# An exponentiated bias bank kept in DRAM, and the context scores of head 0 inside the projection stage

## The chip, the cores and the metric

The kernel runs as one program on the 8 cores of one Trainium2 chip. Four cores work on context tokens, four on latent tokens; all run the same instructions on their own data. The metric is the device time of the slowest core in microseconds.

## The reference

One inference step of a trunk of two layers. In every layer three head groups read the same normed input: a pooling mixer, a Hyena long convolution whose implicit filters go through an FFT, and a 2-D neighbourhood attention with eight heads of 64. Their outputs are joined, projected, and followed by an MLP. What the change touches is the attention of the latent tokens, one softmax over grid neighbours and all context keys:

```
s_nb  = einsum(q, k_neighbours) * scale + bias       # bias from rel_bias, masked by -inf
s_ctx = einsum(q, k_ctx) * scale                     # 256 context keys
p = softmax(concatenate([s_nb, s_ctx]))
o = p_nb @ v_neighbours + p_ctx @ v_ctx
```

The bias depends on the layer, the head and the place in the grid only, not on the tokens. On the cores with context tokens the same code runs with a bank that leaves the tokens of one sequence only.

## The kernel before, in words

**Scheduling.** The order on each engine is the order of the code. A small class `Sched` puts waits in: `S.op` (L105) and `S.dma` (L115) take names of what an instruction reads and writes, and wait for the last writer and, for a write, for all readers of each name. A name is a whole buffer or one part of it, as the code gives it. DMAs are issued from two queues, SP (`"sp"`) and POOL (`"pool"`), each with eight semaphores in turn; a DMA waits for the eighth before it on its queue. `S.barrier` (L127) makes every engine wait for all others and for all DMAs.

**Stages.** `prologue(l)` for both layers, then the input transposes, then per layer: norm, pooling, attention for heads 0 to 3 (`attn_phase(l, 0)`) and 4 to 7 (`attn_phase(l, 1)`), Hyena, norm, MLP. Each ends with a barrier.

**Prologue.** It works out the layer's adaLN vectors and the spectra of the Hyena filters. The adaLN part is a generator (`adaln_steps`, L315) that is stepped in between (`ada_step`, L358): each step multiplies one slab of `w_mod` and loads another (`wm`, 1 MB, on POOL's queue). The last part of the prologue is the filter loop (L481 to 500, called so in what follows): for each of 32 filters, 16 matmuls with a tile `fw` of the DFT table (512 KB from SP's queue, six buffers), a copy to `kst` on ACT (two buffers, two PSUM banks), and a store of `kst` to `khat` in DRAM on POOL's queue (256 KB). All those stores write the one name `khat`. After every second filter the adaLN generator is stepped once.

**Attention phase.** At its start the bias bank of the phase's first head is loaded into `ebt0` (960 KB, L696), with the weights of the output projection and the context keys `KcT` and values `Vc`. The QKV stage (L818 to 825) goes over 16 tiles of 128 tokens: `stage_mm(i + 1)` projects the next tile on PE, `stage_ew(i)` norms Q and K (ACT copies `qkf`, `vf`, `Vaug`; DVE squares and sums; ACT Ln and Exp for the root `rs`; DVE products), `stage_tr(i - 1)` transposes the tile before through the one bank `psT`, from where DVE copies `QT` (L298) and ACT scales `KT` (L814). Then ACT takes the Exp of `ebt0` in place (L826), and a barrier follows.

The heads come next. `head_ctx_steps` (L870) holds a head's context part: for heads 1 to 3 the load of its bank into the other `ebt` buffer, its Exp on ACT (L879), and eight pairs of a score matmul (L884, one bank `psG0`) and an Exp into `PTc` (L888). For head 0 all pairs run at once ahead of the loop; those of the next head are stepped inside the loop of this one, one step per key tile from the fourth on. The loop over 16 key tiles `j` computes scores for all query tiles that see it (L913, two banks `psS`), their Exp into `PT` (L924), and for query tiles that are complete a product with the bank on DVE (L930; a product is due where the reference adds a bias) and, one `j` later, the product with V on PE (L948, seven matmuls), a reciprocal and a scaling on DVE (L952, L954). `PTc` lies behind a mark (`markB`) from which memory is used anew after the QKV stage.

Of the kernel before, what the change touches and what calls it, by code (L numbers as in the profile page):

```python
# [7 lines left out]
BF16 = mybir.dt.bfloat16  # L8
ALU = mybir.AluOpType
AF = mybir.ActivationFunctionType  # L10
# [4 lines left out]
NT = 2048  # L15
# [189 lines left out]
def build_nc(stop=None, debug=False):  # L205
    nc = bass.Bass("TRN2", target_bir_lowering=False)
# [32 lines left out]
    k_out = nc.dram_tensor("kout", [2, NT, 512], F32, kind="ExternalOutput").ap()  # L239
    v_out = nc.dram_tensor("vout", [2, NT, 512], F32, kind="ExternalOutput").ap()  # L240
    khat = nc.dram_tensor("khat", [2, 32, 128, 512], F32, kind="Internal").ap()

    S = Sched(nc)
    A = Arena(nc)
# [63 lines left out]
    def prologue(l):  # L308
# [6 lines left out]
        def adaln_steps():  # L315
# [37 lines left out]
                    reads=["small"], writes=["nw"])  # L353
            yield

        ada = adaln_steps()

        def ada_step():  # L358
            try:
                next(ada)  # L360
            except StopIteration:
                pass
# [94 lines left out]
        for t in range(16):  # L457
# [10 lines left out]
                writes=["a_t"])  # L468
# [12 lines left out]
        for j in range(32):  # L481
            fw = ring[j % NR]
            fn_ = f"fw{j % NR}"
            bank, bname = BANKS[j % 2]
            src, sname = (a_t, "a_t") if j < 16 else (d_t, "d_t")

            def mm(e, fw=fw, bank=bank, src=src):
                ins = None
                for s_ in range(16):
                    ins = e.matmul(bank, lhsT=fw[:, s_, :], rhs=src[:, s_, :], start=(s_ == 0),  # L490
                                   stop=(s_ == 15))
                return ins
            S.op("pe", mm, reads=[fn_, sname], writes=[bname])
            if j + NR < 32:
                load_fw(j + NR)
            ks = kst[j % 2]
            copy_op("act", ks[:, :], bank, [bname], [f"kst{j % 2}"])
            S.dma("pool", khat[l, j], ks[:, :], reads=[f"kst{j % 2}"], writes=["khat"])
            if j % 2 == 1:
                ada_step()  # L500
        for _ in range(20):
            ada_step()
        S.barrier()

    for l in range(2):
# [83 lines left out]
    def wout_load(l, row0, nk):  # L589
        wo = A.s("wo", [128, nk, D], BF16)  # L590
        load_w(wo[:, :, :], w_out[l], (row0, row0 + nk * 128), (0, D), "wo")
        return wo
# [90 lines left out]
    def attn_phase(l, hh):  # L683
# [8 lines left out]
        gprod = A.s("gprod", [128, 1], F32)  # L692
        gkrow = A.s("gkrow", [128, 256], F32)
        wo_pre = wout_load(l, 512 + hh * 256, 2)
        ebt = [A.s(f"ebt{i}", [128, 30, 128], BF16) for i in range(2)]
        S.dma("sp", ebt[0][:, :, :], bias_d[l, hh * 4].rearrange("p (a k) -> p a k", a=30),  # L696
              writes=["ebt0"])
        markB = A.mark()
        wqkv = WN
# [39 lines left out]
        def stage_mm(i):  # L739
            ts_ = slice(i * 128, (i + 1) * 128)  # L740
            bqk, nqk = BANKS[0] if i % 2 == 0 else BANKS[3]
            bv, nv = BANKS[1] if i % 2 == 0 else BANKS[4]

            def mmqk(e):
                ins = None
                for k in range(8):
                    ins = e.matmul(bqk, lhsT=hT[:, k, ts_], rhs=wqkv[:, k, 0:512], start=(k == 0),
                                   stop=(k == 7))
                return ins
            S.op("pe", mmqk, reads=[f"hT{i // 4}", "wnext"], writes=[nqk])  # L750

            def mmv(e):
                ins = None
                for k in range(8):
                    ins = e.matmul(bv[:, 0:256], lhsT=hT[:, k, ts_], rhs=wqkv[:, k, 512:768],
                                   start=(k == 0), stop=(k == 7))
                return ins
            S.op("pe", mmv, reads=[f"hT{i // 4}", "wnext"], writes=[nv])
# [41 lines left out]
        def stage_tr(i):  # L800
            ts_ = slice(i * 128, (i + 1) * 128)
            qkb = qkb_l[i % 3]
            Nqb = f"qkb{i % 3}"

            def trq(e):
                ins = None
                for c4 in range(4):
                    ins = e.transpose(out=psT[:, c4 * 128:(c4 + 1) * 128],
                                      in_=qkb[:, c4 * 128:(c4 + 1) * 128], identity=identb[:, :])
                return ins  # L810
            S.op("pe", trq, reads=[Nqb, "identb"], writes=["psT"])
            copy_op("dve", QT[:, :, ts_], psT[:, 0:256].rearrange("p (c t) -> p c t", c=2), ["psT"],
                    [f"QT{i}"])
            S.op("act", lambda e: e.activation(  # L814
                out=KT[:, :, ts_], in_=psT[:, 256:512].rearrange("p (c t) -> p c t", c=2),
                func=AF.Identity, scale=gprod[:, 0:1]), reads=["psT", "gprod"], writes=[f"KT{i}"])

        stage_mm(0)  # L818
        for i in range(16):
            if i + 1 < 16:  # L820
                stage_mm(i + 1)
            stage_ew(i)
            if i >= 1:
                stage_tr(i - 1)
        stage_tr(15)
        S.op("act", lambda e: e.activation(out=ebt[0][:, :, :], in_=ebt[0][:, :, :], func=AF.Exp),  # L826
             reads=["ebt0"], writes=["ebt0"])
        S.barrier()

        A.reset(markB)  # L830
# [2 lines left out]
        else:  # L833
            prefetch("hyena", l)
        PT = A.s("PT", [128, 16, 5, 128], BF16)
        PTc = [A.s(f"PTc{i}", [128, 2, NT], BF16) for i in range(2)]
        rcp = [A.s(f"rcp{i}", [128, 1], F32) for i in range(2)]
        psS = [(psS0, ["psS0.0", "psS0.1"]), (psS1, ["psS1.0", "psS1.1"])]
        psOs = [(psO, "psO"), (psG1, "psG1")]
# [27 lines left out]

        pvn = [0]

        def head_ctx_steps(hl):  # L870
            h = hh * 4 + hl
            c, hp = hl // 2, hl % 2
            pr = slice(hp * 64, (hp + 1) * 64)
            eb, ebn = ebt[hl % 2], f"ebt{hl % 2}"
            ptc, ptcn = PTc[hl % 2], f"PTc{hl % 2}"
            if hl > 0:
                S.dma("sp", eb[:, :, :], bias_d[l, h].rearrange("p (a k) -> p a k", a=30), writes=[ebn])
                yield
                S.op("act", lambda e: e.activation(out=eb[:, :, :], in_=eb[:, :, :], func=AF.Exp),  # L879
                     reads=[ebn], writes=[ebn])  # L880
                yield
            for t in range(2):
                for b_ in range(4):
                    S.op("pe", lambda e: e.matmul(  # L884
                        psG0[:, :], lhsT=KcT[pr, c, t * 128:(t + 1) * 128],
                        rhs=QT[pr, c, b_ * 512:(b_ + 1) * 512], start=True, stop=True),
                        reads=["KcT"] + [f"QT{i}" for i in range(b_ * 4, b_ * 4 + 4)], writes=["psG0"])
                    S.op("act", lambda e: e.activation(  # L888
                        out=ptc[:, t, b_ * 512:(b_ + 1) * 512], in_=psG0[:, :], func=AF.Exp, scale=0.125),
                        reads=["psG0"], writes=[f"{ptcn}.{b_}"])  # L890
                    yield

        g0 = head_ctx_steps(0)
        for _ in g0:
            pass
        for hl in range(4):
            h = hh * 4 + hl
            c, hp = hl // 2, hl % 2
# [580 lines left out]
```

How the kernel before makes its waits and increments, by code:

```python
    def _emit_waits(self, waiter, deps, self_n=None):  # L79
        h = self.eng[waiter]
        best = {}
        for tok in deps:
            if tok[0] == "c" and tok[1] == waiter:
                if waiter == "pe":
                    continue
                if self_n is not None and tok[2] < self_n - 2:
                    continue
            key, sem, val = self._tok_wait(tok)
            if self.known[waiter].get(key, 0) >= val:
                continue
            if key not in best or best[key][1] < val:
                best[key] = (sem, val)
        for key, (sem, val) in best.items():
            h.wait_ge(sem, val)
            self.known[waiter][key] = val
# [31 lines left out]
    def barrier(self):  # L127
        toks = []
        for e in ("pe", "act", "dve", "pool"):
            if self.cnt[e] > 0:
                toks.append(("c", e, self.cnt[e]))
        for q in ("sp", "pool"):
            for m in range(max(0, self.dcnt[q] - self.NDMA_SEM), self.dcnt[q]):
                toks.append(("d", q, m))
        for w in ("pe", "act", "dve", "pool", "sp"):
            h = self.eng[w]
            for tok in toks:
                if tok[0] == "c" and tok[1] == w:
                    continue
                key, sem, val = self._tok_wait(tok)
                if self.known[w].get(key, 0) >= val:
                    continue
                h.wait_ge(sem, val)
                self.known[w][key] = val
        self.last_w.clear()
        self.readers.clear()
```

## Time and profile before

| | us |
|---|---|
| median of 2 runs | 3957.15 |
| lowest, highest | 3898.52, 4015.78 |
| the profiled execution, its own time | 3928.31 |
| its span, first to last instruction of the slowest core (core 1) | 3926.8 |
| spans of the other cores | 3866.6 to 3921.6 |
| mean granted TensorE clock of core 1 (share of full speed) | 0.803 |

All rows below are of core 1 in the profiled execution, with times in us from the span's start. PE is TensorE, DVE VectorE, ACT ScalarE, POOL GpSimd, SP SyncE; PEld is TensorE's loading of weights. A row of a timeline gives the start, the duration, the engine, the line of the kernel, the operation, the tile written and those read, the shape and the number of instructions merged in the row; in brackets the engine's idle time before it and what ended it. A DMA's row on a timeline is its issue, not its transfer.

### The profile page before, as it was taken

To read this page: it belongs to the slowest core of one execution; us is meant where nothing else is said; L and a number is where in the kernel's file an instruction comes from. 1 tells how busy PE (TensorE), PEld (TensorE's weight loads), DVE (VectorE), ACT (ScalarE), POOL (GpSimd) and SP (SyncE) were. 2 spreads that over 40 slices of the span, in tenths; PEclk is the share of its full clock that TensorE was granted. 3 is DMA by queue.
4 is the path that set the end of the run, shared out by engine and by line. 5 is a ranking of instruction groups with operands and counts; after the bars stand their busy time and mean duration, and the time that the engine had idled before them with its cause. 6 is when DMAs were issued, how large, how long until landed. Compare 5 with 4: busy or idle time off the path is not lost.

```text
span 3926.8 us, 47066 instructions; the slowest of 8 cores (3866.6 to 3926.8 us)
## 1 busy us (share of the span) xinstructions
PE 2830.2 (72%) x14960; PEld 1342.8 (34%) x14960; DVE 1313.3 (33%) x2572; ACT 979.1 (25%) x1733; POOL 513.3 (13%) x584
## 2 busy tenths in 40 slices
PE   3484376566657767786999956566676868599998
PEld 0131133332223243532444433223224453244444
DVE  3402401553444531232222245354353122322113
ACT  1111112436246300005111152533631000411110
POOL 0010010000000011203332200000001121222330
PEclk9995596785675779887999978567578989699898
DMA  6366274222020058552333022202104766222212
GB/s 130 76 195 136 49 203 139 39 62 48 21 68 21 6 179 252 199 153 33 49 43 43 1 39 54 56 5 59 47 6 144 246 196 197 33 44 33 33 22 86
DMA packets 196687, 338.21 MB, mean 86 GB/s; under 512 B 16542, under 2 KB 125854, under 8 KB 195870
## 3 DMA queue, kind: packets, MB, share of 16 engines
q1 hardware_dynamic: 111008, 242.58, 19.1%
q0 software_dynamic: 85440, 92.62, 14.7%
q8 instruction: 128, 2.10, 0.2%
q14 instruction: 111, 0.91, 0.1%
HBM read 369.03 MB, written 41.94 MB: 105 GB/s over the span
## 4 chain that ended last, share of the span: by engine, by line
PE 43%; DMA 17%; DVE 15%; issue 12%; ACT 9%; SPq 2%; POOL 1%; DVEq 1%; ACTq 0%; POOLq 0%
DMA kb<-khat 7%; DMA khat<-kst 6%; PE psG L1211 6%; PE psG L1233 6%; PE psS L1147 3%; PE psO L1233 3%; PE psS L1233 3%; PE psO L1211 3%; PE psS L1211 3%; PE psG L1012 2%; DVE PT L930 2%; ACT PT L924 2%; SPq L123 2%; DVE tmpn L573 1%; DVE xT L611 1%
## 5 line engine op out<-in xcount | busy, mean ns | idle before, releaser
L1237 DVE SCALAR_TENSOR_TENSOR xT<-psG,modv,xT 128x512 f32<-128x512 f32 x128 | 96.2, 751 | 608.5 <-PE psG L1233 608.5
L1218 POOL TENSOR_TENSOR act<-rl 128x512 bf16<-128x512 bf16 x256 | 266.0, 1039 | 201.1 <-ACT rl L1215 201.1
L1233 PE MATMUL psG<-act,wr 128*128 128x512 bf16 x1024 | 243.3, 393 | 0.0
L924 ACT ACTIVATE PT<-psS 128x384 bf16<-128x384 f32 (+4 forms) x384 | 198.6, 526 | 122.1 <-PE psS L913 76.1
L1211 PE MATMUL psG<-hT,wr 128*128 128x512 bf16 x896 | 211.5, 391 | 0.0
L913 PE MATMUL psS<-QT,KT 64*128 64x512 bf16 (+1 forms) x448 | 175.2, 485 | 44.1 <-ACT PT L924 42.1
L490 PE MATMUL psG<-a_t,fw 128*128 128x512 bf16 x512 | 128.7, 414 | 107.4 <-DVE a_t L466 76.0
L1215 ACT ACTIVATE rl<-psG 128x512 bf16<-128x512 f32 x128 | 76.5, 598 | 507.8 <-PE psG L1211 506.4
L1147 PE MATMUL psS<-ivr,Yf 128*128 128x512 bf16 x640 | 166.4, 390 | 18.6 <-POOL Yf L1129 18.0
L930 DVE TENSOR_TENSOR PT<-PT,ebt 128x640 bf16<-128x640 bf16 x256 | 118.5, 484 | 138.6 <-ACT PT L924 138.6
L1104 PE MATMUL psG<-zt,fwr 128*128 128x256 bf16 x1024 | 132.5, 293 | 38.8 <-DVE tt L1120 15.6
L543 ACT ACTIVATE hT<-xT 128x512 bf16<-128x512 f32 x64 | 39.8, 628 | 454.5 <-DVE xT L611 354.1
L1233 PEld LDWEIGHTS psG<-act,wr 128*128 128x128 bf16 x1024 | 102.9, 100 | 129.7 <-issue 37.7
L555 PE MATMUL psG<-hT,onesm 128*128 128x512 bf16 x128 | 52.7, 586 | 126.7 <-DVE hT L547 126.7
L1211 PEld LDWEIGHTS psG<-hT,wr 128*128 128x128 bf16 x896 | 89.7, 100 | 112.4 <-issue 28.8
L1233 PE MATMUL psO<-act,wr 128*128 128x512 bf16 x512 | 127.8, 395 | 0.0
L1104 PEld LDWEIGHTS psG<-zt,fwr 128*128 128x128 bf16 x1024 | 105.8, 105 | 64.3 <-issue 45.3
L1233 PE MATMUL psS<-act,wr 128*128 128x512 bf16 x512 | 127.5, 394 | 0.0
L123 POOL DMA_DIRECT2D wo<-w_out x8 | 5.6, 706 | 912.9 <-DVE xT L611 526.4
L1104 PE MATMUL psO<-zt,fwr 128*128 128x256 bf16 x512 | 76.5, 314 | 60.3 <-DVE tt L1120 36.5
L490 PE MATMUL psG<-d_t,fw 128*128 128x512 bf16 x512 | 112.3, 379 | 9.2 <-ACT kst L296 9.2
L296 ACT COPY kst<-psG 128x512 f32<-128x512 f32 x64 | 37.6, 587 | 316.2 <-DMA khat<-kst 208.5
(224 smaller groups left out, 4664.1 us busy)
## 6 DMA issues: line engine op xcount, KB each, us to landing
fwr<-fwd SPq DMA_DIRECT2D x128, 512.0 KB, 4.7
ivr<-inv SPq DMA_DIRECT2D x256, 256.0 KB, 4.9
fw<-fwd SPq DMA_DIRECT2D x64, 512.0 KB, 4.7
wm<-w_mod POOLq DMA_DIRECT2D x24, 1024.0 KB, 12.4
khat<-kst POOLq DMA_DIRECT2D x64, 256.0 KB, 3.0
kb<-khat SPq DMA_DIRECT2D x128, 128.0 KB, 4.7
wr<-w_down POOLq DMA_DIRECT2D x16, 1024.0 KB, 9.9
ebt<-biasbank SPq DMA_DIRECT2D x16, 960.0 KB, 5.1
```

The lines of the kernel that those rows point to most:

```text
L123: self.eng[q].dma_start(out=out, in_=in_).then_inc(self.dsem[q][r], 16)
L490: ins = e.matmul(bank, lhsT=fw[:, s_, :], rhs=src[:, s_, :], start=(s_ == 0), stop=(s_ == 15))
L913: ins = e.matmul(pS[:, c0:c1], lhsT=KT[pr, c, j * 128:(j + 1) * 128], rhs=QT[pr, c, i0 * 128 + c0:i0 * 128 + c1], start=True, stop=True)
L924: S.op("act", lambda e, r0=r0, n=n: e.activation(out=pt_out(r0, n, j), in_=pS[:, (r0 - i0) * 128:(r0 - i0 + n) * 128].rearrange("p (i q) - ...
L930: S.op("dve", lambda e: e.tensor_tensor(out=PT[:, i, :, :], in0=PT[:, i, :, :], in1=eb[:, pid_attn(i) * 5:pid_attn(i) * 5 + 5, :], op=ALU. ...
L1012: ins = e.matmul(bank, lhsT=whyp[:, k, fc * 128:(fc + 1) * 128], rhs=hT[:, k, b * 512:(b + 1) * 512], start=(k == 0), stop=(k == 7))
L1104: ins = e.matmul(bank[:, 0:256], lhsT=fw[:, s_, :], rhs=zt[:, s_, :], start=(s_ == 0), stop=(s_ == 15))
L1147: ins = e.matmul(acc_b[cc * 2 + tb][0], lhsT=Yf[:, jj, cc * 128:(cc + 1) * 128], rhs=iv[:, tb * 512:(tb + 1) * 512], start=(jj == 0), stop ...
L1211: ins = e.matmul(bank, lhsT=wt[:, k, (fc % 4) * 128:(fc % 4 + 1) * 128], rhs=hT[:, k, bs], start=(k == 0), stop=(k == 7))
L1218: S.op("pool", lambda e, fc=fc, bs=bs, r_=r_: e.tensor_tensor(out=act[:, fc, bs], in0=r_[:, :], in1=r_[:, :], op=ALU.mult), reads=[rn_], w ...
L1233: ins = e.matmul(bank, lhsT=wt[:, fc, (dc % 4) * 128:(dc % 4 + 1) * 128], rhs=act[:, fc, bs], start=(fc == 0), stop=(fc == 7))
L1237: S.op("dve", lambda e, dc=dc, bs=bs, bank=bank: e.scalar_tensor_tensor(out=xT[:, dc, bs], in0=bank, scalar=modv[:, l, 40 + dc:41 + dc], i ...
```

## The change

The Exp of the bias bank is taken once in the prologue, for all eight heads of the layer, and kept in DRAM as `ebank`; the attention phases load from there and take no Exp of a bank. In the prologue a second generator, stepped with the adaLN one after every second filter, loads one head's bank (SP queue), takes its Exp in place (ACT) and stores it (POOL queue); loads come after filters 1, 5, 9 and so on to 29, Exps and stores after 3, 7, 11 to 31. The context scores of head 0 move into the QKV stage: after the transposes of tiles 3, 7, 11 and 15 the scores of a block of four tiles are taken, two pairs each, through the bank `psO`. `head_ctx_steps` moves up with them and now goes over blocks first and key halves second; `PTc` is allocated ahead of the mark.

```diff
+    ebank = nc.dram_tensor("ebank", [2, 8, 128, 30 * 128], BF16, kind="Internal").ap()
...
+        ebuf = [A.s(f"ebuf{i}", [128, 30 * 128], BF16) for i in range(2)]
+
+        def ebank_steps():
+            for h in range(8):
+                eb_, en_ = ebuf[h % 2], f"ebuf{h % 2}"
+                S.dma("sp", eb_[:, :], bias_d[l, h], writes=[en_])
+                yield
+                S.op("act", lambda e, eb_=eb_: e.activation(out=eb_[:, :], in_=eb_[:, :], func=AF.Exp),
+                     reads=[en_], writes=[en_])
+                S.dma("pool", ebank[l, h], eb_[:, :], reads=[en_], writes=["ebank"])
+                yield
+
+        ebk = ebank_steps()
...
             S.dma("pool", khat[l, j], ks[:, :], reads=[f"kst{j % 2}"], writes=["khat"])
             if j % 2 == 1:
                 ada_step()
+                next(ebk, None)
         for _ in range(20):
             ada_step()
+        for _ in ebk:
+            pass
         S.barrier()
...
+        PTc = [A.s(f"PTc{i}", [128, 2, NT], BF16) for i in range(2)]
         ebt = [A.s(f"ebt{i}", [128, 30, 128], BF16) for i in range(2)]
-        S.dma("sp", ebt[0][:, :, :], bias_d[l, hh * 4].rearrange("p (a k) -> p a k", a=30),
+        S.dma("sp", ebt[0][:, :, :], ebank[l, hh * 4].rearrange("p (a k) -> p a k", a=30),
               writes=["ebt0"])
...
+        def head_ctx_steps(hl, cbank=None, cname="psG0", blocks=range(4)):
+            if cbank is None:
+                cbank = psG0
...
+            if hl > 0:
+                S.dma("sp", eb[:, :, :], ebank[l, h].rearrange("p (a k) -> p a k", a=30), writes=[ebn])
+                yield
+            for b_ in blocks:
+                for t in range(2):
+                    S.op("pe", lambda e: e.matmul(
+                        cbank[:, :], lhsT=KcT[pr, c, t * 128:(t + 1) * 128],
+                        rhs=QT[pr, c, b_ * 512:(b_ + 1) * 512], start=True, stop=True),
+                        reads=["KcT"] + [f"QT{i}" for i in range(b_ * 4, b_ * 4 + 4)], writes=[cname])
+                    S.op("act", lambda e: e.activation(
+                        out=ptc[:, t, b_ * 512:(b_ + 1) * 512], in_=cbank[:, :], func=AF.Exp,
+                        scale=0.125), reads=[cname], writes=[f"{ptcn}.{b_}"])
+                    yield
+
...
             if i >= 1:
                 stage_tr(i - 1)
+                if (i - 1) % 4 == 3:
+                    for _ in head_ctx_steps(0, psO, "psO", blocks=[(i - 1) // 4]):
+                        pass
         stage_tr(15)
-        S.op("act", lambda e: e.activation(out=ebt[0][:, :, :], in_=ebt[0][:, :, :], func=AF.Exp),
-             reads=["ebt0"], writes=["ebt0"])
+        for _ in head_ctx_steps(0, psO, "psO", blocks=[3]):
+            pass
         S.barrier()
...
-        PTc = [A.s(f"PTc{i}", [128, 2, NT], BF16) for i in range(2)]
...
-        g0 = head_ctx_steps(0)
-        for _ in g0:
-            pass
```

The old `head_ctx_steps`, which is taken out at its place behind the barrier, differs from the new one by its load from `bias_d`, its Exp of the bank and the order of its two loops.

## Rows read from the trace of the kernel before

**Rows 1.** Busy time by stretch: filter loop of layer 0, first attention phase
```profile
core 1: us, PE busy (x) PEld busy (x) DVE busy (x) ACT busy (x) POOL busy (x), PEclk, DMA share, GB/s
163.90:318.40 154.50, 125.98 (x736) 57.44 (x736) 1.24 (x6) 19.27 (x33) 21.05 (x36) 0.94 0.62 170
...
788.00:1062.00 274.00, 174.44 (x1012) 76.06 (x1012) 127.65 (x331) 116.75 (x238) 4.76 (x6) 0.64 0.16 40
```

**Rows 2.** Waits of POOL in the filter loop: total us, times, longest
```profile
POOL khat L123 <- DMA khat<-kst: 117.0, 29, 12.7
```

**Rows 3.** Timelines of POOL and PE in the filter loop of layer 0
```profile
250.50 20.88 PE L490 MATMUL psG<-d_t,fw 128*128 128x512 bf16 x96
...
252.96 0.54 POOL L123 DMA_DIRECT2D khat<-kst  x1 [2.43 <-DMA khat<-kst]
...
289.35 0.54 POOL L123 DMA_DIRECT2D khat<-kst  x1 [2.96 <-DMA khat<-kst]
...
312.68 0.54 POOL L123 DMA_DIRECT2D khat<-kst  x1 [2.30 <-DMA khat<-kst]
315.52 0.54 POOL L123 DMA_DIRECT2D khat<-kst  x1 [2.30 <-DMA khat<-kst]
```

**Rows 4.** Busy time by stretch: the halves of both filter loops
```profile
163.90:250.00 86.10, 69.22 (x478) 32.70 (x479) 1.24 (x6) 8.68 (x15) 10.78 (x18) 0.92 0.74 180
250.00:318.00 68.00, 56.76 (x260) 24.74 (x257) 0.00 (x0) 10.20 (x19) 10.26 (x19) 0.96 0.47 159
474.50:558.00 83.50, 68.70 (x480) 32.45 (x481) 1.23 (x6) 8.80 (x15) 11.31 (x18) 0.90 0.75 188
558.00:622.00 64.00, 56.07 (x257) 24.60 (x255) 0.00 (x0) 9.98 (x17) 9.27 (x18) 1.00 0.49 162
```

**Rows 5.** DMA issues of the page: KB each, median us to landing
```profile
wm<-w_mod POOLq DMA_DIRECT2D x24, 1024.0 KB, 12.4
...
ebt<-biasbank SPq DMA_DIRECT2D x16, 960.0 KB, 5.1
```

**Rows 6.** Timeline of ACT, first attention phase
```profile
869.78 0.58 ACT L296 COPY qkf<-psS 128x512 f32<-128x512 f32 x1
...
887.25 3.39 ACT L826 ACTIVATE ebt<-ebt 128x3840 bf16<-128x3840 bf16 x1
...
903.16 1.07 ACT L924 ACTIVATE PT<-psS 128x384 bf16<-128x384 f32 x2
```

**Rows 7.** Timeline of PE, first attention phase
```profile
892.04 0.58 PE L884 MATMUL psG<-QT,KcT 64*128 64x512 bf16 x1 [5.65 <-issue]
893.46 0.58 PE L884 MATMUL psG<-QT,KcT 64*128 64x512 bf16 x1 [0.84 <-ACT PTc L888]
...
902.36 0.95 PE L913 MATMUL psS<-QT,KT 64*128 64x384 bf16 x2
```

**Rows 8.** Timeline of DVE, end of the first QKV stage
```profile
869.03 0.28 DVE L298 COPY QT<-psT 128x256 bf16<-128x256 bf16 x1
...
886.49 0.29 DVE L298 COPY QT<-psT 128x256 bf16<-128x256 bf16 x1 [1.41 <-PE psT L808]
```

**Rows 9.** Timeline of DVE: bias products of heads 1 and 3
```profile
936.86 1.29 DVE L930 TENSOR_TENSOR PT<-PT,ebt 128x640 bf16<-128x640 bf16 x3 [4.09 <-ACT PT L924]
...
941.49 0.49 DVE L930 TENSOR_TENSOR PT<-PT,ebt 128x640 bf16<-128x640 bf16 x1 [0.63 <-ACT PT L924]
...
996.54 1.30 DVE L930 TENSOR_TENSOR PT<-PT,ebt 128x640 bf16<-128x640 bf16 x3 [4.10 <-ACT PT L924]
...
1000.45 0.48 DVE L930 TENSOR_TENSOR PT<-PT,ebt 128x640 bf16<-128x640 bf16 x1
```

**Rows 10.** Busy time by stretch: end of the QKV stage, the four heads
```profile
876.30:887.40 11.10, 1.17 (x8) 0.69 (x8) 5.78 (x13) 3.68 (x12) 0.00 (x0) 0.50 0.14 47
...
902.40:1021.20 118.80, 83.00 (x585) 35.85 (x583) 54.41 (x192) 71.19 (x124) 0.87 (x1) 0.50 0.12 26
```

**Rows 11.** Chain of waits inside head 1: start us, us, what
```profile
943.93 0.56 PE psO L948 x7
```

**Rows 12.** DMA queue in 930 to 940 us: packets, MB, share of 16 engines
```profile
q1 hardware_dynamic: 144, 0.98, 29.4%
```

More of the change, by code:

```diff
@@ L816, in stage_tr @@
                 func=AF.Identity, scale=gprod[:, 0:1]), reads=["psT", "gprod"], writes=[f"KT{i}"])
+        def head_ctx_steps(hl, cbank=None, cname="psG0", blocks=range(4)):
+            if cbank is None:
+                cbank = psG0
+            h = hh * 4 + hl
+            c, hp = hl // 2, hl % 2
+            pr = slice(hp * 64, (hp + 1) * 64)
+            eb, ebn = ebt[hl % 2], f"ebt{hl % 2}"
+            ptc, ptcn = PTc[hl % 2], f"PTc{hl % 2}"
+            if hl > 0:
[11 more added lines that the diff above has]
+                    yield
         stage_mm(0)
@@ L868, in attn_phase @@
         pvn = [0]
[L870 to L891, printed above, removed]
-        g0 = head_ctx_steps(0)
-        for _ in g0:
-            pass
         for hl in range(4):
```

## The prediction, made before the changed kernel was run

> **What bounds the kernel now.** I read the table of stretches first, then the waits, then the timelines engine by engine. The table [rows 1] shows that no engine fills the two stages which the change touches. In the filter loop of one prologue (154.5 us) PE works 126.0 us, ACT only 19.3 and the DMA engines stand at a share of 0.62. In one attention phase (274 us) PE works 174, DVE 128 and ACT 117 us. So both stages are held by chains, and the question is what a step costs on its chain.
>
> In the filter loop the chain is the store. All stores to `khat` carry one name, so each waits until the one before has landed: POOL waited 117.0 us, 29 times, for exactly that [rows 2]. Undisturbed, a store follows the last after 315.52 - 312.68 = 2.84 us; while the `fw` loads run, nine periods take 289.35 - 252.96 = 36.4 us, 4.04 each [rows 3]. The first 16 filters of a prologue take 86.1 and 83.5 us, the other 16 take 68.0 and 64.0 [rows 4]. What the first halves have more is four `wm` loads each, on the same POOL queue: (18.1 + 19.5) / 8 = 4.7 us for one load.
>
> In the QKV stage of an attention phase the chain goes round through ACT and DVE once per tile: the `QT` copy starts at 869.03 [rows 8], `KT` and then `qkf` of the next tile follow on ACT at 869.78 [rows 6], and DVE needs `qkf` to go on. ACT has gaps in each round, but not at this place: whatever is put between `KT` and the next `qkf` delays the ring in full.
>
> **The change part by part.**
>
> *Attention, end of the QKV stage.* Now: last `QT` copy ends at 886.49 + 0.29 = 886.78 [rows 8], Exp of `ebt0` takes 3.39 us from 887.25 [rows 6], and 892.04 - 890.64 = 1.40 us later, behind the barrier, PE starts the eight serial score/Exp pairs, one per 893.46 - 892.04 = 1.42 us [rows 7]. The first Exp of a head's own scores comes at 903.16 [rows 6], 0.80 us after its matmul at 902.36 [rows 7]. Then: two pairs (block 3) from 886.78 to 889.62, 1.40 for the barrier, 0.80 for the first scores: 891.82. Saved: 903.16 - 891.82 = 11.3 us per phase.
>
> *Attention, inside the QKV stage.* Blocks 0 to 2 are put there three times, two pairs each. They can start when the `QT` copy ends, 869.31, take 2 x 1.42 = 2.84 us because both use the one bank `psO`, and end at 872.15, where `qkf` now starts at 869.78: 2.4 us each, 7.2 per phase. Behind these matmuls PE has the next tile's projection queued (in-order); it moves from before the copy to after the second pair. I count nothing for that, because the ring needs its result only a round later; if the projection ends late, it costs up to about 1 us more per block. Bounds per block: 0 (the two Exps fall into ACT's gaps) to 3.4. Net per phase 11.3 - 7.2 = 4.1 us, four phases: 16.5.
>
> *Attention, heads.* Twelve Exps of 3.4 us leave ACT, but a head is paced by the round bias product, PV, reciprocal, scaling on DVE and PE. In a head with the Exp the fourth product comes 941.49 - 936.86 = 4.63 us after the first, having waited 0.63 us for ACT; in the last head of the phase, which has no Exp of a bank, 1000.45 - 996.54 = 3.91 us [rows 9]. So the Exp of 3.4 us costs 0.7 us on the chain, and 12 x 0.7 = 8 us are won, with 0 and 12 x 3.4 = 41 as bounds. Fetching `ebt` from `ebank` in place of `biasbank` is the same load of the same size: nothing.
>
> The attention part gives 16.5 + 8 = 24.5 us. The memory that moves (`PTc` ahead of the mark) issues nothing.
>
> *Prologue.* Sixteen times in all: a load of 960 KB on the SP queue, an Exp on ACT, a store of 960 KB on the POOL queue. ACT: the Exp is issued right after a `kst` copy and holds the next copy for 3.4 us, but that copy has to wait for a landing anyway, a store later. SP: the load waits for its buffer, free since six filters, and the next `fw` load behind it is six filters ahead of PE: nothing. POOL: the next `khat` store is issued after the bank's store, which waits for the Exp, and its data then queue behind 960 KB. No row has a 960 KB store on this queue. Nearest are the `wm` load (1 MB written, 12.4 us to landing, 4.7 us in the loop by rows 4) and the load of the bank itself (960 KB, 5.1 us to landing) [rows 5]. By landing times the store is worth 4.7 x 5.1 / 12.4 = 1.9 us. The load is on the other queue but on the same DMA engines: 512 KB of `fw` per filter go with 4.04 - 2.84 = 1.2 us more per store, of which 0.64 are only PE's own pace (six filters in 20.88 us, 3.48 each [rows 3]), so 960 KB cost about 1.1 (0.56 x 960 / 512). Together 3.0 us. The last one of a prologue stands at the end, ahead of the barrier: Exp and landing come to 3.4 + 5.1 us after the last copy, and since the last `khat` store is still under way for a good part of them I price it like the others. So 16 x 3.0 = 48 us. Bounds: 0, if the loop's slack (the DMA engines' idle 38%) takes all of it, and 16 x 2 x 4.7 = 150, if each transfer costs what a `wm` load costs. I take 48, nearer to the bank's own row.
>
 With that in place of 1.9 the sum would be 16 x 3.35 = 54 us; no run here shows it yet.
>
> *Sum.* 48 - 24.5 = 23.5 us more. The profiled execution took 3928.3 us (span 3926.8 and 1.5 around it), so 3952 us. The median of the two runs shown, 3957, lies 29 us above that execution; I build on the execution.
>
> **The rivals.**
>
> A, the prologue's part is hidden and the kernel ends faster. The mechanism: the bank's transfers fit into the gaps of the DMA engines in the second halves, where their share is 0.47 and 0.49 [rows 4], and PE, not the store, sets the pace there. It decides if a filter behind a bank's store takes no longer than one without. For it: PE is busy 56.8 of 68 us. Against: the store chain's waits, which have no slack while `fw` loads run. Time: 3928.3 - 24.5 = 3904 us, and down to 3875 (4 x 7.2 less) if the Exps inside the QKV stage cost little too.
>
> B, the DMA engines become the bound of the filter loop. In the first half they stand at 0.74 of 86.1 us = 64 us; a bank's load alone took 29.4% of 10 us = 2.9 us of all sixteen [rows 12], so four loads and four stores add 23.5: 87 us, the whole present length. Against: the second half has room (0.47 x 68 + 23.5 = 55.5). If every transfer costs as a `wm` load: 3928.3 + 150 - 24.5 = 4054 us.
>
> C, TensorE stays at its higher level in the heads. The granted clock is 0.50 from 876.3 on and through all of the heads [rows 10], that is 1.2 GHz; it fell when the last projections were done, and the pause of 5.65 us before 892.04 [rows 7] goes away with the change. Seven PV matmuls stand in the chain with 0.56 us [rows 11]; halved in 13 rounds of 16 heads they give 58 us: 3952 - 58 = 3894. Against: the level fell before that pause, and with PE busy 83 of 118.8 us it never rose [rows 10]. The Trainium skill ("TensorE: Matmul & The Clock Gate", section on HAM oscillation) says that idle gaps throttle the clock and the work after them starts cold; by that rule a shorter gap could keep the heads warm.
>
> **How the numbers follow.** Forecast 0.57, A 0.23, B 0.13, C 0.05, the rest for a mix. A change of 2% is 79 us; about that is what a measurement of this kernel can tell from no change. Only B and what lies between it and the forecast is slower than 4007: 0.14. A needs 79 us, which the attention stages hardly hold (4 x 11.3 + 41 = 86 with everything hidden): faster 0.04. Within 2%: 0.82. The forecast's own range, with 1.5 to 5 us per bank and 0 to 3.4 us per block, is 3915 to 3990; the whole range takes in A and half of the way to B: 3885 to 4025.
>
> **What would show it.** Right: the filter loops near 175 us in place of 154.5 and 150.3; the gap of a `khat` store behind a bank's store 2 us or more over its neighbours; the `qkf` copy after tiles 3, 7 and 11 about 2.4 us late; the first Exp of head 0 some 5 us after the last `QT` copy; the fourth bias product 3.9 us after the first in all heads. Wrong: filter loops under 160 us (A) or over 200 (B); a granted clock over 0.5 in the heads (C); a QKV round with the scores that is no longer than 5.3 us.

## The result, and the profile after

The changed kernel takes 3954.03 us in the median of its runs (3937.97 to 4130.71), the kernel before 3957.11 beside it (3881.49 to 4088.35). In some executions a few cores have a lower TensorE clock for a while, as cores 0 and 1 of the profiled execution before had in the second MLP; the medians hold such runs, the ratio leaves them out. It is 1.0133, with the interval 1.0075 to 1.0192. So the change costs 1.3%, some 51 us on a core's 3872 (the median span of cores 4 to 7 before). The forecast was 3952, as 0.6% over the execution that I built on. The absolute number is nearly met, but by luck: the base was 56 us too high and the cost of the change some 30 us too low.

The first error is the base. The table of stretches shows the second MLP of the kernel before on core 1, from which all my rows came, and on core 2 (columns as in [rows 1]):

```profile
3402.80:3926.80 524.00, 509.33 (x2168) 226.95 (x2166) 107.21 (x144) 85.87 (x144) 143.48 (x140) 0.89 0.24 47
...
3393.20:3873.60 480.40, 461.60 (x2128) 215.97 (x2166) 107.25 (x144) 85.73 (x144) 143.61 (x140) 0.99 0.30 51
```

The same work took 44 us more on core 1, at a mean granted clock of 0.89 in place of 0.99. Six of the eight cores ended between 3866.6 and 3875.2; the slowest core's 3926.8 was no base for a sum of 24 us.

The second error is the size of the prologue's part. The halves of both filter loops after the change, on core 4, the slowest, cut at the issue of the 16th `khat` store of each loop ([rows 4] are cut at the end of the 16th filter's matmuls, in layer 0 some 6 us ahead of that store):

```profile
165.70:279.20 113.50, 76.27 (x491) 35.46 (x501) 1.17 (x6) 23.19 (x21) 13.46 (x22) 0.83 0.76 207
279.20:359.70 80.50, 56.45 (x233) 23.79 (x235) 0.00 (x0) 22.94 (x22) 11.88 (x22) 0.91 0.66 231
516.30:627.50 111.20, 77.63 (x503) 36.35 (x512) 1.16 (x6) 24.41 (x22) 13.47 (x23) 0.85 0.79 216
627.50:713.20 85.70, 56.41 (x220) 22.79 (x225) 0.00 (x0) 22.01 (x20) 12.78 (x23) 0.86 0.64 220
```

Against [rows 4] (86.1, 68.0, 83.5, 64.0) every half is longer, those without `wm` loads too. PE does the same work at a lower granted clock: on core 1 the first loop has 135.9 us of PE's busy time at 0.86, before 126.0 at 0.94 [rows 1]:

```profile
163.80:356.80 193.00, 135.91 (x736) 59.41 (x736) 1.13 (x6) 46.35 (x42) 25.35 (x44) 0.86 0.75 218
```

The mean DMA share stays at 0.64 to 0.79: by these rows alone nothing is full. The waits of the first loop, same core, name the same chain as [rows 2], and more of it:

```profile
POOL khat L123 <- DMA khat<-kst: 139.1, 27, 16.7
ACT kst L297 <- DMA khat<-kst: 120.0, 22, 14.0
...
PE psG L504 <- ACT kst L297: 51.3, 12, 12.0
```

The last line is the one that costs: PE stands for 51 us because a landing holds a `kst` copy and the copy holds the PSUM bank. Before, on core 1, it stood for 20.9:

```profile
PE psG L490 <- ACT kst L296: 20.9, 10, 5.9
```

As means over the cores, for both loops together, PE's wait for a `kst` copy grew by 53 us, its own busy time by 17 and the stretch behind its last matmul by 7 (cores 2 and 3 of the kernel before, whose granted clock was 0.78 in layer 1, left out). PE waited for no `fw` load. The timeline of POOL shows where the landings are late:

```profile
255.43 0.54 POOL L123 DMA_DIRECT2D khat<-kst  x1 [2.32 <-DMA khat<-kst]
259.21 0.54 POOL L123 DMA_DIRECT2D khat<-kst  x1 [3.23 <-ACT ebuf L364]
259.76 0.54 POOL L123 DMA_DIRECT2D ebank<-ebuf  x1
265.74 0.54 POOL L123 DMA_DIRECT2D khat<-kst  x1 [5.44 <-DMA khat<-kst]
273.31 0.54 POOL L123 DMA_DIRECT2D khat<-kst  x1 [7.03 <-DMA khat<-kst]
276.42 0.54 POOL L123 DMA_DIRECT2D khat<-kst  x1 [2.58 <-DMA khat<-kst]
279.24 0.54 POOL L123 DMA_DIRECT2D khat<-kst  x1 [2.28 <-DMA khat<-kst]
280.47 0.54 POOL L123 DMA_DIRECT2D ebank<-ebuf  x1 [0.69 <-ACT kst L297]
```

After a bank's store (`ebank`) the next two `khat` stores come 265.74 - 259.21 = 6.5 and 7.6 us after the one before them, the next ones 3.1 and 2.8. And the table of stretches of the same core, cut at those stores, shows what the mean hid:

```profile
255.00:260.00 5.00, 5.00 (x22) 2.13 (x21) 0.00 (x0) 4.35 (x3) 1.32 (x3) 0.90 0.14 52
260.00:266.00 6.00, 5.66 (x54) 2.86 (x54) 0.91 (x5) 0.58 (x1) 0.56 (x2) 1.00 0.94 274
266.00:274.00 8.00, 4.08 (x18) 1.70 (x19) 0.00 (x0) 0.58 (x1) 0.82 (x2) 0.94 0.94 367
274.00:280.00 6.00, 5.95 (x23) 2.44 (x23) 0.00 (x0) 4.03 (x3) 1.08 (x2) 0.79 0.28 99
280.00:285.00 5.00, 5.00 (x25) 2.29 (x24) 0.00 (x0) 0.93 (x2) 1.08 (x2) 1.00 1.00 340
```

The last column but one is the DMA share. It goes 0.14, 0.94, 0.94, 0.28, 1.00: the engines stand at 0.94 for 14 us, with the bank's store, the next bank's load and the `fw` loads behind it all at once, and then nearly idle. A `khat` store that falls into such a burst lands late. Before the change the same place of the loop (core 1) had an even load:

```profile
252.00:257.00 5.00, 5.00 (x25) 2.28 (x24) 0.00 (x0) 1.17 (x2) 1.08 (x2) 1.00 0.72 239
257.00:262.00 5.00, 5.00 (x25) 2.29 (x24) 0.00 (x0) 0.59 (x1) 0.54 (x1) 1.00 0.67 229
262.00:267.00 5.00, 5.00 (x25) 2.29 (x24) 0.00 (x0) 1.17 (x2) 0.85 (x2) 1.00 0.69 206
```

The attention did what was forecast. ACT in the QKV stage, a round without scores and the one after tile 3 (core 4):

```profile
907.68 0.58 ACT L297 COPY qkf<-psG 128x512 f32<-128x512 f32 x1
...
913.29 0.60 ACT L853 ACTIVATE PTc<-psO 128x512 bf16<-128x512 f32 x1 [0.26 <-PE psO L849]
914.76 0.60 ACT L853 ACTIVATE PTc<-psO 128x512 bf16<-128x512 f32 x1 [0.88 <-PE psO L849]
915.25 0.58 ACT L297 COPY qkf<-psS 128x512 f32<-128x512 f32 x1
...
920.51 0.58 ACT L297 COPY qkf<-psG 128x512 f32<-128x512 f32 x1
...
983.82 4.71 ACT L940 ACTIVATE PT<-psS 128x384 bf16<-128x384 f32 x9 [1.77 <-PE psS L929]
```

The round with two pairs takes 915.25 - 907.68 = 7.57 us, the next one 5.26: 2.3 us for a block. On DVE the last `QT` copy and the first and fourth bias product of head 0:

```profile
978.86 0.29 DVE L299 COPY QT<-psT 128x256 bf16<-128x256 bf16 x1 [1.41 <-PE psT L826]
987.94 1.29 DVE L946 TENSOR_TENSOR PT<-PT,ebt 128x640 bf16<-128x640 bf16 x3 [8.79 <-ACT PT L940]
...
991.79 0.48 DVE L946 TENSOR_TENSOR PT<-PT,ebt 128x640 bf16<-128x640 bf16 x1
```

Head 0's first Exp comes 983.82 - 979.15 = 4.7 us after that copy's end (16.4 before, [rows 6, 8]), and the fourth product 3.85 us after the first. The granted clock stays at its lower level, 0.50 or 1.2 GHz (core 4, the four heads):

```profile
983.80:1100.00 116.20, 80.41 (x583) 35.46 (x582) 54.03 (x192) 60.92 (x120) 2.16 (x3) 0.50 0.18 40
```

### The profile page after: what moved, and what is told of

The parts are those of the page before. It is cut to its first block, busy times and chain, and to the rows that moved or that the text cites. A ratio compares the mean times of both kernels' runs of the same rounds, so it can differ in the third digit from the quotient of the medians.

```text
span 3941.0 us, 46951 instructions; the slowest of 8 cores (3913.0 to 3941.0 us)
## 1 busy us (share of the span) xinstructions
PE 2763.4 (70%) x14776; PEld 1333.6 (34%) x14960; DVE 1311.5 (33%) x2572; ACT 979.2 (25%) x1734; POOL 521.7 (13%) x600
## 4 chain that ended last, share of the span: by engine, by line
PE 43%; DMA 19%; DVE 15%; issue 11%; ACT 8%; SPq 2%; POOL 1%; DVEq 1%; ACTq 0%; another core or an unknown queue 0%; POOLq 0%
DMA khat<-kst 8%; DMA kb<-khat 7%; PE psG L1227 6%; PE psG L1249 6%; PE psS L1163 3%; PE psS L1227 3%; PE psO L1227 3%; PE psS L1249 3%; PE psO L1249 3%; PE psG L1028 2%; DVE PT L946 2%; ACT PT L940 2%; SPq L123 1%; PE psO L964 1%; DVE xT L628 1%
## 5 line engine op out<-in xcount | busy, mean ns | idle before, releaser
L1249 PE MATMUL psG<-act,wr 128*128 128x512 bf16 x1004 | 230.1, 379 | 1.1
L1227 PE MATMUL psG<-hT,wr 128*128 128x512 bf16 x878 | 201.2, 379 | 0.9
L1120 PE MATMUL psG<-zt,fwr 128*128 128x256 bf16 x1024 | 142.7, 308 | 49.5 <-DMA fwr<-fwd 29.6
L504 PE MATMUL psG<-d_t,fw 128*128 128x512 bf16 x502 | 125.7, 409 | 40.0 <-ACT kst L297 38.9
L504 PEld LDWEIGHTS psG<-a_t,fw 128*128 128x128 bf16 x512 | 53.7, 107 | 209.2 <-issue 165.4
```

Source lines behind the costliest of these rows:

```text
L1120: ins = e.matmul(bank[:, 0:256], lhsT=fw[:, s_, :], rhs=zt[:, s_, :], start=(s_ == 0), stop=(s_ == 15))
L1227: ins = e.matmul(bank, lhsT=wt[:, k, (fc % 4) * 128:(fc % 4 + 1) * 128], rhs=hT[:, k, bs], start=(k == 0), stop=(k == 7))
L1249: ins = e.matmul(bank, lhsT=wt[:, fc, (dc % 4) * 128:(dc % 4 + 1) * 128], rhs=act[:, fc, bs], start=(fc == 0), stop=(fc == 7))
```

## The experiments

The theories, as the expectations name them, on what the bank costs in the filter loops. Theory 1: the order on POOL's queue, where a `khat` store stands behind the bank's store. Theory 2: the traffic through the 16 DMA engines that all queues share; as 2a by the latency of one store after another, as 2b by throughput. Theory 3: the Exp on ACT, which holds the next `kst` copy.

All were read by stage. The table gives us, as means over the eight cores of the profiled execution: the two filter loops (from the first matmul with `fw` to the start of the next prologue, the second one to the first input transpose), all four QKV stages (from the copy of `KcT` to the first neighbour score), and the four groups of heads (from there to the first transpose of their output). The loops of e7_names and e9_after_names are means over cores 0 to 3, 6 and 7 alone: on cores 4 and 5 the granted clock in the first loop was 0.78 to 0.84, on the six 0.95 to 0.96 and 0.86 to 0.89. With all eight cores both loops would be 285.7 and 345.5, which are the figures that later expectations start from.

| kernel | loop 0 | loop 1 | both | against before | QKV | heads |
|---|---|---|---|---|---|---|
| before | 151.1 | 156.6 | 307.7 | | 410.1 | 479.6 |
| after | 192.3 | 192.3 | 384.6 | +76.9 | 397.6 | 469.5 |
| e1_ctx | 151.7 | 154.5 | 306.2 | -1.5 | 410.3 | 480.0 |
| e2_bank | 191.5 | 192.8 | 384.3 | +76.6 | 398.3 | 472.5 |
| e3_load | 175.5 | 174.6 | 350.1 | +42.4 | 396.2 | 469.3 |
| e4_load_exp | 170.9 | 175.5 | 346.4 | +38.7 | 398.0 | 469.2 |
| e5_store | 170.1 | 173.2 | 343.3 | +35.6 | 396.8 | 469.9 |
| e6_sp | 192.1 | 188.9 | 381.0 | +73.3 | 396.7 | 469.7 |
| e7_names | 136.6 | 142.0 | 278.6 | -29.1 | 410.2 | 479.5 |
| e9_after_names | 170.9 | 172.9 | 343.8 | +36.1 | 397.9 | 469.7 |
| e13_before_kst | 132.1 | 136.1 | 268.2 | -39.5 | 410.7 | 479.1 |
| e11_after_kst | 157.6 | 161.7 | 319.2 | +11.5 | 396.2 | 469.1 |
| e8_early | 152.6 | 153.1 | 305.7 | -2.0 | 396.0 | 469.5 |
| e12_early_kst | 132.5 | 135.0 | 267.5 | -40.2 | 396.4 | 469.9 |

After against before: 76.9 - 12.5 - 10.1 = 54 us, which is the 1.3%.

### The two halves of the change alone

**e1_ctx**: the kernel before, with head 0's scores moved; the Exps of the bank stay in the attention.

```diff
+                if (i - 1) % 4 == 3:
+                    for _ in head_ctx_steps(0, psO, "psO", blocks=[(i - 1) // 4]):
+                        pass
```

> Only the move of head 0's context scores into the QKV stage; the bank is loaded raw and its Exp taken in the attention phase as before, nothing is added to the prologue. If the attention part works as the changed kernel's rows show it, without its Exps: filter loops at 150 to 160 us as before, QKV stages about 1 us shorter or even (the pairs cost 2.3 us three times, the pause is 8.5 us shorter, the Exp of 3.4 us stays), heads unchanged near 120 us; total 0 to 10 us less than before. If the gain of the changed kernel's attention came from the moved scores alone: QKV stages 3 us shorter and heads 2.4 us shorter, 21 us in all.

**e2_bank**: the changed kernel, with head 0's scores back behind the barrier.

```diff
-        for _ in head_ctx_steps(0, psO, "psO", blocks=[3]):
-            pass
...
+        for _ in head_ctx_steps(0):
+            pass
```

> Only the bank in the prologue; the scores of head 0 stay behind the barrier. Both theories of the loss put it into the filter loops: 190 to 198 us each in place of 153, as in the changed kernel. Attention: the four Exps of 3.4 us ahead of the barrier go, QKV stages 3.4 us shorter, heads 2.4 us shorter. A loss that stays away here would speak for a cause in the moved scores.

e1_ctx has a ratio of 1.0005 (0.9970 to 1.0041) and no column of the table off by more than 2.1 us. e2_bank took 3941.84 us in one execution and has all of the loss in the filter loops, and 18.9 of the 22.6 us of the gain in the attention. So moving the scores is worth nothing beside the Exp at the end of the stage and 3.7 us in four phases without it, within what one execution tells. By the rows six pairs of 1.42 are saved at the end of a stage and three blocks of 2.3 paid inside, 1.6 us per phase; but of the 3.7 only 0.7 lies in the QKV stages and 3.0 in the heads, and why is not shown. The gain is that of the Exps that left.

### Load, Exp and store apart

**e3_load**: the bank's loads without Exp and store. **e4_load_exp**: loads and Exps. **e5_store**: stores alone, of buffers that DVE sets to one at the start. The first diff is what e3_load leaves out of the changed kernel (e4_load_exp keeps the Exp), the second is e5_store's.

```diff
-                S.op("act", lambda e, eb_=eb_: e.activation(out=eb_[:, :], in_=eb_[:, :], func=AF.Exp),
-                     reads=[en_], writes=[en_])
-                S.dma("pool", ebank[l, h], eb_[:, :], reads=[en_], writes=["ebank"])
```

```diff
+        for i in range(2):
+            S.op("dve", lambda e, i=i: e.memset(ebuf[i][:, :], 1.0), writes=[f"ebuf{i}"])
...
-                S.dma("sp", eb_[:, :], bias_d[l, h], writes=[en_])
...
-                S.op("act", lambda e, eb_=eb_: e.activation(out=eb_[:, :], in_=eb_[:, :], func=AF.Exp),
-                     reads=[en_], writes=[en_])
```

> The bank is loaded in the filter loop, but its Exp and its store are left out; attention multiplies by the raw bank. Theory 1 (the loss is the store ahead of the khat stores on the POOL queue): filter loops at most 5 us longer than before, 153 to 160. Theory 2 (the loss is traffic through the 16 DMA engines, whichever queue it comes from): half of the 38 us or more, 170 to 180. Theory 3 (the Exp holds ACT): as before, 153.

> The bank's store alone: buffers set to one at the start, no load and no Exp in the filter loop; attention multiplies by the raw bank. Theory 1 (POOL queue): nearly the whole loss, filter loops at 185 to 195. Theory 2 (DMA traffic): half, 170 to 180. Theory 3 (Exp on ACT): 153 to 158.

> The changed kernel with the loads and the Exps of the bank in the filter loops, but without the 16 stores; the heads load the relative bias itself, unexponentiated, so the attention's weights are not those of the reference. Theory 2 (traffic): the Exp on ACT costs nothing, the two filter loops take what they took with loads alone, 350 us within 4. Theory 3 (the Exp on ACT): 16 Exps of 3.4 us add up to 54 us to that, so 365 to 405 us.

One load costs 42.4 / 16 = 2.65 us, one store 35.6 / 16 = 2.2, and they add up: 78.0 against 76.9 for both with the Exp. Exps on top of the loads add nothing (38.7 against 42.4). Theory 3 falls, for this loop, in which a copy waits for a landing anyway. The first loop in the tables of stretches of e3_load, e4_load_exp and e5_store, core 1:

```profile
165.20:344.60 179.40, 133.26 (x736) 58.62 (x736) 1.18 (x6) 18.72 (x32) 21.04 (x36) 0.88 0.66 191
```

```profile
165.00:335.60 170.60, 131.37 (x736) 58.52 (x736) 1.16 (x6) 46.13 (x42) 21.05 (x36) 0.90 0.68 201
```

```profile
163.40:336.50 173.10, 129.71 (x736) 57.77 (x736) 1.11 (x6) 18.76 (x32) 25.29 (x44) 0.90 0.68 198
```

ACT's busy time, the fourth after the length, is 18.7 without and 46.1 with the Exps, and the loop is no longer for it.

### The queue

**e6_sp**: the changed kernel with the bank's store on SP's queue.

```diff
-                S.dma("pool", ebank[l, h], eb_[:, :], reads=[en_], writes=["ebank"])
+                S.dma("sp", ebank[l, h], eb_[:, :], reads=[en_], writes=["ebank"])
```

> The bank's store goes out on the SP queue in place of POOL's. Theory 1 (order on the POOL queue): the store's share of the loss goes, filter loops 192 to 175. Theory 2 (traffic through the shared DMA engines): no change, 188 to 196; a new wait of SP for the Exp in front of the fw loads is covered by six buffers.

Both loops took 381.0 us against 384.6, and the whole 3932.16 in one execution. Theory 1 falls: a `khat` store is as late without the bank's store ahead of it on its queue. At the same place of the loop (core 4) the stores on POOL's queue are 6.5, 7.6 and 3.0 us apart:

```profile
254.03 0.54 POOL L123 DMA_DIRECT2D khat<-kst  x1 [2.90 <-ACT ebuf L364]
260.51 0.54 POOL L123 DMA_DIRECT2D khat<-kst  x1 [5.94 <-DMA khat<-kst]
268.07 0.54 POOL L123 DMA_DIRECT2D khat<-kst  x1 [7.01 <-DMA khat<-kst]
271.08 0.54 POOL L123 DMA_DIRECT2D khat<-kst  x1 [2.47 <-DMA khat<-kst]
```

The Trainium skill says so of the queues ("DMA: Bandwidth & Descriptors", section on issuing engines that are not separate DMA queues): what different engines issue runs on the same 16 DMA engines. These rows agree.

### Latency or throughput

**e7_names**: the kernel before, each `khat` store of a loop with a name of its own, so that none waits for the one before. **e9_after_names**: the same edit on the changed kernel.

```diff
-            S.dma("pool", khat[l, j], ks[:, :], reads=[f"kst{j % 2}"], writes=["khat"])
+            S.dma("pool", khat[l, j], ks[:, :], reads=[f"kst{j % 2}"], writes=[f"khat{j}"])
```

> The kernel before, but each khat store writes a name of its own, so a store no longer waits until the one before has landed. Theory 2a (the loop is paced by the latency of one store after the other): filter loops go from 154 to 115 to 130, where PE's 32 x 3.48 us is the floor. Theory 2b (the loop is paced by the DMA engines' throughput): they stay above 140.

> The changed kernel with a name for each khat store. Theory 2a (the bank's transfers cost because they lengthen the landing of a store that the next one waits for): the bank costs at most 10 us per loop over the kernel before with names, so 120 to 140. Theory 2b (the sixteen DMA engines are full): it still costs 30 us or more, above 150.

The names give 29.1 us without the bank and 40.8 with it, and the bank still costs 343.8 - 278.6 = 65 us, over 30 per loop, as 2b has it. e7_names, at 137 and 142 us per loop, lies between the two theories. What waits now in the first loop of e9_after_names (core 1):

```profile
ACT kst L297 <- DMA khat<-kst: 91.3, 15, 15.9
...
PE psG L504 <- ACT kst L297: 36.7, 9, 12.8
```

The wait for a landing has only moved: from the store on POOL to the copy on ACT, which needs one of two `kst` buffers back.

**e13_before_kst** and **e11_after_kst**: e7_names and e9_after_names with six `kst` buffers.

```diff
-        kst = [A.s(f"kst{i}", [128, 512], F32) for i in range(2)]
+        kst = [A.s(f"kst{i}", [128, 512], F32) for i in range(6)]
...
-            ks = kst[j % 2]
+            ks = kst[j % 6]
```

> The kernel before, with its own name for each of the 32 khat stores of a loop (as in e7_names) and six kst buffers in place of two, so that a store that lands late no longer holds up the ACT copy and, through it, PE. The two filter loops took 285.7 us in e7_names and 307.7 before. If what is left of the first half of a loop is the traffic of the prologue's matrices (theory 2), little comes of the buffers: 270 to 286 us for both loops. If it is the latency of a store behind two buffers (the rival), the loops fall to what TensorE needs, 32 times 2.84 us each, some 91 us plus the first matrix: 200 to 230 us for both.

> The changed kernel with its own name for each khat store and six kst buffers in place of two. With names alone (e9_after_names) the two filter loops took 345.5 us, 60 more than e7_names: so the bank still cost 60 us, with the ACT copies waiting 91 us per loop for a kst buffer on core 1. If the bank's cost is traffic through the shared engines (theory 2), it stays within 10 us of 60 over e13_before_kst, so 320 to 346 us. If it is the latency of single stores held up by 960 KB bursts (the rival), six buffers ride over the bursts, and the loops come within 20 us of e13_before_kst.

e13_before_kst took 3835.23 us and its loops 268.2, e11_after_kst 3867.16 and 319.2, in one execution each. The bank costs 51 us between them, 3.2 per head; by the bounds of the expectation that is theory 2, and the rival with its 20 us is out. The first loop of e13_before_kst, and then of e11_after_kst, in the tables of stretches (core 1):

```profile
163.50:293.30 129.80, 120.75 (x736) 56.65 (x736) 1.23 (x6) 18.78 (x32) 21.01 (x36) 0.97 0.73 203
```

```profile
164.40:328.40 164.00, 127.69 (x736) 57.89 (x736) 1.18 (x6) 46.34 (x41) 25.32 (x44) 0.91 0.88 257
```

Without the bank PE is busy for 120.75 of 129.8 us. The expectation for e13_before_kst took 2.84 us, the distance of two stores, for what TensorE needs per filter; it needs 3.48 [rows 3], 111 us per loop. So its 200 to 230 us for both loops could hardly be reached, and 268.2 speaks for neither side: PE's wait for a `kst` copy is gone (0.1 us in both loops, as a mean over the cores), and PE sets the pace. With the bank the DMA engines stand at 0.88 over the whole loop. The DMA issues of e11_after_kst in that loop (KB each, median us to landing):

```profile
fw<-fwd SPq DMA_DIRECT2D x26, 512.0 KB, 9.4
khat<-kst POOLq DMA_DIRECT2D x32, 256.0 KB, 10.8
ebuf<-biasbank SPq DMA_DIRECT2D x8, 960.0 KB, 10.5
```

A `khat` store lands 10.8 us after its issue, against 3.3 in the first loop of after (core 4), and no copy waits for it. What waits now in the first loop of e13_before_kst, and then of e11_after_kst (core 1):

```profile
PE psS L334 <- DMA wm<-w_mod: 5.3, 1, 5.3
```

```profile
ACT ebuf L364 <- DMA ebuf<-biasbank: 22.6, 5, 7.5
...
PE psS L335 <- DMA wm<-w_mod: 17.9, 3, 10.9
PE psG L504 <- ACT kst L297: 9.2, 2, 5.3
```

PE waits for the `wm` loads of the adaLN steps, and for `kst` copies that stand on ACT behind a bank's Exp, which itself waits for its load; it never waits for `fw`. As means over the cores, for both loops together, the 51 us are 20 of waits for `wm`, 12 of waits for copies, 10 behind the last matmul and 8 of PE's own busy time at a lower granted clock.

So of the 77 us 26 went with the store chain (2a), which stood still in each burst, and 51 stayed. That all of these are throughput (2b) is not shown. In the two rows above the engines work 0.88 x 164.0 = 144 us against 0.73 x 129.8 = 95; as 144 is more than the 129.8 that the loop takes without the bank, an estimate from these rows is that some 14 of the loop's 34 us more stay under any order of these transfers. For the rest a rival is open: the Exp in ACT's order and the place of the `wm` loads, neither of which was varied with six buffers.

### The bank in another place

**e8_early**: the changed kernel with the bank's steps in the two loops ahead of the filter loop, after every second of their steps; the first `fw` loads are issued ahead of them too. **e12_early_kst**: the same with the names and six buffers.

```diff
+            if t % 2 == 1:
+                next(ebk, None)
...
                 ada_step()
-                next(ebk, None)
```

> The changed kernel with the bank's loads, Exps and stores stepped in the two loops ahead of the filter loop, where DMA share is 0.22 and ACT is idle for half of the time or more. If the loss is only the place: filter loops back to 150 to 158, the loops ahead at most 10 us longer, total 20 us (0.5%) below before. If the transfers cost wherever they are: the loops ahead take the 38 us per layer.

> The changed kernel with the bank's steps moved out of the filter loop into the two loops ahead of it (as in e8_early), with its own name for each khat store and six kst buffers. Against the kernel before: the attention part saves 22 us as in every run with the bank, the two loops ahead cost 8 more as in e8_early, and the filter loops take what they take in e13_before_kst. By theory 2 (270 to 286 us there) the whole is 35 to 50 us faster than before, a ratio of 0.987 to 0.991; by the rival on latency (200 to 230 us there) it is 90 to 120 us faster, 0.969 to 0.977. No gain over e8_early (0.997) would mean that the time freed in the filter loops comes back behind them.

The stretch from the start of a prologue to its first filter matmul grows by 5.4 us in e8_early and 5.7 in e12_early_kst, for both layers together (321.4 before, 326.8, 327.1); this is the price of the bank with the first `fw` loads, which moved too. The filter loops of e12_early_kst, 267.5, are those of e13_before_kst. e8_early has a ratio of 0.9971 (0.9923 to 1.0018) to before, e12_early_kst of 0.9858 (0.9803 to 0.9914), at 3827.51 us. By stages the latter is 40.2 + 23.4 - 5.7 = 58 us; 1.42% of 3872 is 55. It is faster than the kernel before, a little more so than theory 2 had it, while the changed kernel is slower. Most of that is the names and the buffers: e13_before_kst, which has no bank, took 3835.23 us, and the bank in its new place adds 23.4 - 5.7 = 18 us by stages. The stages of e8_early sum to some 20 us of gain and the ratio to 11, with an interval that holds both nothing and 20; that is left so.

## Why the prediction was wrong

**The step that failed** is the price of a bank's head in the filter loop: 3.0 us, as 1.1 for the load and 1.9 for the store, 48 in all. It measured 4.8, as 2.65 and 2.2, 77 in all. The store was nearly right, by luck, since it was priced by POOL's queue.
The load cost more than twice its price. I had scaled it from what `fw` loads cost a `khat` store, after taking off what was PE's pace. But `fw` loads come singly, in an evenly loaded stretch (0.67 to 0.72); a bank's load makes a burst with the `fw` loads behind it, in which the engines are nearly full. It needs no store for that: in e3_load (core 1) a bank's load is issued at 253.45 us, and the stretches around it, with the DMA share in the last column but one, are

```profile
248.00:253.00 5.00, 5.00 (x31) 2.38 (x30) 0.00 (x0) 0.59 (x1) 0.54 (x1) 0.99 0.15 42
253.00:258.00 5.00, 5.00 (x52) 2.64 (x49) 0.92 (x5) 0.58 (x1) 0.54 (x1) 1.00 0.94 321
258.00:263.00 5.00, 2.97 (x15) 1.21 (x14) 0.00 (x0) 0.58 (x1) 0.54 (x1) 1.00 0.86 313
263.00:268.00 5.00, 4.96 (x24) 2.11 (x23) 0.00 (x0) 0.58 (x1) 0.54 (x1) 1.00 0.43 169
```

The load's own row, 2.9 us of all sixteen engines [rows 12], stood in the text, and I used it for rival B alone. The sum had no term for TensorE itself: with the longer waits its granted clock in the loops fell from some 0.93 to 0.86, and 17 of the 77 us are its own work, done more slowly. That the waits lower the clock is read from these rows, not tried by itself.

**The base** failed too: 3928.3 was a core with 44 us of its own in the second MLP. That other cores ended from 3866.6 on stood in the table ahead of the prediction, and I did not ask which core was the odd one. From 3872 the same sum gives 3896, and the profiled cores of after have medians of 3927.7 and 3929.7 on the two dies; so the 3954 of the result is no confirmation of 3952.

**Prologue, the mechanism.** Right in part: loops of 192 us lie between the forecast's 175 and B's 200, and a late `khat` store behind the bank's is what the timeline shows, by 3.4 to 4.8 us over its neighbours where I had 2 or more. Not seen: the queue order, on which I put the store's price, has next to no part (3.6 us in e6_sp); and the store chain, which I took for the loop's nature, was a name and two buffers: 40 of 308 us (e13_before_kst). That the Exp and SP's order cost nothing was right for this loop; with six buffers PE does wait for copies behind an Exp (9.2 us on core 1 in the first loop of e11_after_kst).

**Attention.** Forecast 24.5, measured 22.6. Inside the QKV stage 2.3 per block against 2.4, at the end 16.4 - 4.7 = 11.7 saved against 11.3, the first Exp 4.7 us after the copy against some 5. By these rows QKV should win 4.8 per phase, by the stages it is 3.1; the heads have 2.5 where 2.0 was forecast, and part of the difference is where the boundary falls. The rest was not followed up. The 0.7 us per Exp in the heads came out as 10.1 / 12 = 0.8, or as 7.1 / 12 = 0.6 in e2_bank, where the scores did not move.

**The rivals.** A falls in its place: no half of a loop hides the bank, not even the second ones with their mean share of 0.47, which grew as much as the first (cut at the 16th store in both kernels, means over the cores: 21 and 20 us more in layer 0, 18 and 18 in layer 1). B had the right resource and too high a price: 150 by the `wm` load, against 77. Its point of decision, the mean share of a half, was wrong: the bursts stand at 0.94 to 1.00 in a loop whose mean is 0.72. C falls: 0.50 all through the heads. The stretch between the last `QT` copy and head 0's first Exp shrank from 16.4 to 4.7 us, and the level did not move; so it was not that gap which kept it low, and by this row the section on HAM oscillation in the Trainium skill ("TensorE: Matmul & The Clock Gate"), where gaps let the clock fall, does not decide here.

## What to carry to other kernels

Price an added transfer by the time of all sixteen engines that it takes (its share times its stretch), and charge that in full wherever small transfers are waited for one after another: here a load is 2.9 us by [rows 12] and cost the loop 2.65. A mean share of 0.5 to 0.6 was no room here, since the traffic was not even at the scale of one transfer. Before hiding work in a loop, ask why the loop waits: here one name for 32 stores and two staging buffers made both loops 40 us longer than names and six buffers do, and a bank put where no such chain runs cost 5.7 us in place of 77. And take the base of a small sum from cores that agree, not from the slowest one.

## What the runs showed of the hardware

- The mean DMA share of a filter loop's half was 0.64 to 0.79 after the change (core 4), while around the middle of the first loop it went from 0.14 to 0.94, down to 0.28 and up to 1.00 within 30 us.
- Load and store of the bank, on different queues and in opposite directions, add up in the loop: 42.4 and 35.6 alone, 76.9 together. They share the engines, not only the queue: moving the store to the other queue changed 3.6 of 384.6 us.
- With a name for each store and six buffers, both loops took 319.2 us though a 256 KB store landed after 10.8 us in the median; with one name and two buffers they took 384.6 with 3.3 us.
- The 736 matmuls of a filter loop took TensorE 126.0 us at a mean granted clock of 0.94 (before, core 1) and 135.9 at 0.86 (after, core 1), with no work added on TensorE.
